# Index units placed by VectorE's room, and rotary partner rows without permutation matmuls

### What does this kernel compute?

```python
def rope(x, pos):                       # x1, x2: lower and upper half of the rows of a head
    ...
    return jnp.concatenate([x1 * cos - x2 * sin, x2 * cos + x1 * sin], axis=-1)

def partial_rope(x, pos):               # index heads: only 32 of 64 rows are turned
    return jnp.concatenate([rope(x[..., :IDX_ROPE_DIM], pos), x[..., IDX_ROPE_DIM:]], axis=-1)

def project(hn, pos, w_in, g_ik, b_ik):
    z = hn @ w_in
    ...
    q, k = rope(q, pos), rope(k, pos)
    qi = partial_rope(qi, pos)
    ki = partial_rope(layernorm(ki, g_ik, b_ik), pos)
    glu = cu[..., :CONV_CH] * jax.nn.sigmoid(cu[..., CONV_CH:])

def dsa_attend(q, qi, wi, q_pos, k, v, ki, k_pos, topk):
    logits = jnp.einsum('bthd,bsd->bths', qi, ki)
    score = jnp.einsum('bths,bth->bts', jax.nn.relu(logits), wi)
    score = jnp.where(causal, score, NEG)
    _, sel = lax.top_k(score, topk)
    ...                                 # softmax attention over the selected keys
```

### Which lines change?

In the plan, an up slot takes at most three index units (four for the last tile); for tiles 1 and 2 a unit is placed only where the room left covers its whole cost; and tile 1 starts with 15,000 ns less room. In the input projection the ten permutation products of each tile are gone. For the key and the queries ScalarE writes the partner rows, 32 partitions at a time, from the projection's bank into the auxiliary bank. For the index key and index queries VectorE forms them with a stream shuffle within groups of 32 partitions. TensorE now waits for these readers before it fills a bank again.

```diff
 OUT_PAIRS = KT_D // 2
+HALF_TURN = [(r + 16) % 32 for r in range(32)]
 UP_PAIRS = FT
...
 FIRST_UP = HALF_FT + 1
+SELECT_NS = 15000
...
     if kind == "up":
-        return 4700, 4
+        return 4700, 4 if g == 3 else 3
     if kind == "down":
...
-        left = 0
+        left = -SELECT_NS if g == 1 else 0
         for slot in slots(g, mine):
...
                     break
-                elif left <= 0 or not more or (step[0] == "index" and not units):
+                elif left <= 0 or not more:
+                    break
+                elif step[0] == "index" and (not units or g in (1, 2) and left < cost(step)):
                     break
...
         raw_full = sem("raw_ready")
-        aux_full = sem("aux_ready")
+        aux_full = sem("idx_key_mean_ready")
+        turned = sem("partner_rows_ready")
         aux_free = sem("aux_bank_free")
...
             n = Counts(pe)
-            item, sqs, aux, toks, su = [0], [0], [0], [0], [0]
+            item, sqs, toks = [0], [0], [0]
             mm = nc.tensor.matmul
...
-            def to_aux(t, ready, matrix, src):
-                pe.wait_ge(ready, n.next(ready))
-                pe.wait_ge(aux_free, n.next(aux_free))
-                mm(AUXB[aux[0] % 2][:, 0:t.n], mat[matrix], src, start=True, stop=True).then_inc(aux_full, 1)
-                aux[0] += 1
+            def key_mean(t, ready, value, bank, src):
+                pe.wait_ge(ready, value)
+                pe.wait_ge(aux_free, 7 * t.q + 3 - bank)
+                mm(AUXB[bank][:, 0:t.n], mat["mean64"], src, start=True, stop=True).then_inc(aux_full, 1)
...
                             pe.wait_ge(glu_done, 4 * t.q + j - 1)
+                        elif t.sample:
+                            pe.wait_ge(turned, 5 * t.q)
+                        elif not t.glu_first:
+                            pe.wait_ge(turned, 5 * t.q + 3 + 2 * j)
                         s = weights()
...
                     pe.wait_ge(l_read, blocks[4].logit0)
-                to_aux(t, raw_full, "swap64", RAW[:, 0, 0:t.n])
-                to_aux(t, raw_full, "mean64", RAW[:, 1, 0:t.n])
+                key_mean(t, raw_full, 10 * t.q + 2, 1, RAW[:, 1, 0:t.n])
                 for p in range(1, 5):
...
                         pe.wait_ge(glu_done, 4 * t.q + 4)
+                    if p == 2:
+                        pe.wait_ge(turned, 5 * t.q + 1)
+                    elif p > 2:
+                        pe.wait_ge(raw_full, 10 * t.q + 2 * p - 2)
                     group(t, banks[p % 2][0], s, 0, t.x1)
                     if p == 1:
-                        to_aux(t, var_in, "mean64", T3[:, 0:t.n])
+                        key_mean(t, var_in, t.q + 1, 0, T3[:, 0:t.n])
                     group(t, banks[p % 2][1], s, 1, t.x1)
-                    if p == 1:
-                        to_aux(t, kin_full, "swap32", RAW[:, 1, 0:t.n])
-                    else:
-                        for m in range(2):
-                            to_aux(t, raw_full, "swap32" if p <= 3 else "swap64", RAW[:, m, 0:t.n])
-                half = t.blocks // 2
-                for b in range(half):
-                    token_block(b)
-                for m in range(2):
-                    to_aux(t, raw_full, "swap64", RAW[:, m, 0:t.n])
-                for b in range(half, t.blocks):
+                for b in range(t.blocks):
                     token_block(b)
...
                     glu_pairs()
+                def partner(src, use, scale):
+                    if t.sample and use == 0:
+                        ac.wait_ge(l_read, blocks[4].logit0)
+                    ac.wait_ge(aux_free, 7 * q + max(use + 1, 2))
+                    for r in range(0, P, 32):
+                        ins = A.mul(AUXB[use % 2][r:r + 32, 0:w], src[r ^ 32:(r ^ 32) + 32, :], scale)
+                    ins.then_inc(turned, 1)
                 for m in range(2):
...
                     A.copy(RAW[:, m, 0:w], PP[m][:, 0:w]).then_inc(raw_full, 1)
+                    if m == 0:
+                        partner(PP[0][:, 0:w], 0, 1.0)
...
-                ac.wait_ge(aux_full, 12 * q + 3)
+                ac.wait_ge(aux_full, 2 * q + 2)
                 std(RS[:, 0, 0:w], AUXB[0][:, 0:w], 1.0, std_a)
...
                         ac.wait_ge(rope_done, 10 * q + 2 * p + m - 1)
-                        A.mul(RAW[:, m, 0:w], PP[2 * (p % 2) + m][:, 0:w], 1.0 if p <= 2 else 0.125)\
-                            .then_inc(raw_full, 1)
+                        src, scale = PP[2 * (p % 2) + m][:, 0:w], 1.0 if p <= 2 else 0.125
+                        A.mul(RAW[:, m, 0:w], src, scale).then_inc(raw_full, 1)
+                        if p > 2:
+                            partner(src, 2 * p + m - 3, scale)
                 def token_block(b):
...
             n = Counts(ve)
-            aux, ropes, tapped = [0], [0], {}
+            ropes, tapped = [0], {}
             W = nc.vector
...
-            def next_aux():
-                ve.wait_ge(aux_full, n.next(aux_full))
-                aux[0] += 1
-                return AUXB[(aux[0] - 1) % 2]
-            def rope(t, raw, table, dst):
+            def rope(t, raw, table, dst, use=None):
...
                 ropes[0] += 1
-                W.tensor_tensor(T1[:, 0:w], raw, t.rope[:, table, 0:w], ALU.mult)
-                S = next_aux()
-                W.tensor_tensor(T2[:, 0:w], S[:, 0:w], t.rope[:, table + 1, 0:w], ALU.mult).then_inc(aux_free, 1)
-                n.next(aux_free)
-                ve.wait_ge(aux_free, n.now(aux_free, 2))
+                sin = t.rope[:, table + 1, 0:w]
+                if use is None:
+                    W.stream_shuffle(T2[:, 0:w], raw, HALF_TURN).then_inc(dve_step, 1)
+                    W.tensor_tensor(T1[:, 0:w], raw, t.rope[:, table, 0:w], ALU.mult)
+                    ve.wait_ge(dve_step, n.next(dve_step))
+                    step(W.tensor_tensor(T2[:, 0:w], T2[:, 0:w], sin, ALU.mult))
+                else:
+                    W.tensor_tensor(T1[:, 0:w], raw, t.rope[:, table, 0:w], ALU.mult)
+                    ve.wait_ge(turned, n.next(turned))
+                    W.tensor_tensor(T2[:, 0:w], AUXB[use % 2][:, 0:w], sin, ALU.mult).then_inc(aux_free, 1)
+                    n.next(aux_free)
+                    ve.wait_ge(aux_free, n.now(aux_free, 2))
                 W.tensor_tensor(dst, T1[:, 0:w], T2[:, 0:w], ALU.add).then_inc(rope_done, 1)
...
                 ve.wait_ge(raw_full, n.next(raw_full))
-                rope(t, RAW[:, 0, 0:w], 0, t.kt[:, 0:w])
+                rope(t, RAW[:, 0, 0:w], 0, t.kt[:, 0:w], 0)
                 ve.wait_ge(raw_full, n.next(raw_full))
-                S = next_aux()
-                W.tensor_tensor(RAW[:, 1, 0:w], RAW[:, 1, 0:w], S[:, 0:w], ALU.subtract).then_inc(cen_full, 1)
+                ve.wait_ge(aux_full, 2 * q + 1)
+                W.tensor_tensor(RAW[:, 1, 0:w], RAW[:, 1, 0:w], AUXB[1][:, 0:w], ALU.subtract).then_inc(cen_full, 1)
                 ve.wait_ge(cen_full, q + 1)
-                n.next(aux_full)
-                aux[0] += 1
                 ve.wait_ge(std_a, n.next(std_a))
...
                         dst = (t.qi if p <= 2 else t.queries)[:, 2 * ((p - 1) % 2) + m, 0:w]
-                        rope(t, RAW[:, m, 0:w], 2 if p <= 2 else 0, dst)
+                        if p <= 2:
+                            rope(t, RAW[:, m, 0:w], 2, dst)
+                        else:
+                            rope(t, RAW[:, m, 0:w], 0, dst, 2 * p + m - 3)
                     if p == 1 and before is not None:
...
```

### What does the profiler show before the change?

The page is one execution under the profiler, slowest core; times in us unless marked ns, Lnnn a source line. Parts: engine busy times, 40 slices in busy tenths (PEclk is TensorE's granted clock), DMA queues, the critical chain, the costliest instruction groups (busy, mean ns, idle before and its releaser), DMA issues.

```text
span 4213.7 us, 40412 instructions
## 1 busy us (share of the span) xinstructions
PE 3945.9 (94%) x13224; PEld 2024.8 (48%) x13224; DVE 2656.3 (63%) x4869; ACT 1088.6 (26%) x2166; POOL 804.4 (19%) x1089
## 2 busy tenths in 40 slices
PE   8978898999989999999989999899989889999997
PEld 3643343444444444444444444344434447777775
DVE  6785868879764358897785449999788421321313
ACT  1124102212134123212155122212125541220211
POOL 5440005555000000000000009997000000000000
PEclk9969999999999999999999999999999999999999
DMA  4352124444221211122211212111220093112221
GB/s 146 121 141 71 60 70 138 139 148 151 93 101 41 70 60 67 61 77 75 71 57 36 70 60 80 48 68 67 78 69 9 1 268 112 60 64 71 70 80 52
DMA packets 157636, 349.76 MB, mean 83 GB/s; under 512 B 21488, under 2 KB 103920, under 8 KB 135824
## 3 DMA queue, kind: packets, MB, share of 16 engines
q1 hardware_dynamic: 124112, 274.74, 19.7%
q0 software_dynamic: 33344, 72.68, 6.0%
HBM read 334.33 MB, written 55.16 MB: 92 GB/s over the span
## 4 chain that ended last, share of the span: by engine, by line
PE 75%; DVE 18%; ACT 3%; issue 2%; DMA 1%; SPq 0%; POOL 0%; DVEq 0%; ACTq 0%; POOLq 0%
PE ps L1042 31%; PE ps L1040 16%; PE ps L1055 12%; DVE t_t L2186 6%; PE ps L1219 3%; PE ps L1259 3%; PE ps L1270 3%; PE ps L1103 2%; DVE arena L2454 1%; DVE arena L2141 1%; PE ps L1406 1%; DVE threshold_tried L2190 1%; PE ps L1079 1%; DVE arena L2243 1%; ACT arena L1659 1%
## 5 line engine op out<-in xcount | busy, mean ns | idle before, releaser
L1042 PE MATMUL ps<-arena,weight_ring 128*128 128x512 f32 x3936 | 1719.1, 597 | 13.4 <-DVE arena L1998 8.9
L1042 PEld LDWEIGHTS ps<-arena,weight_ring 128*128 128x128 f32 x3936 | 750.0, 191 | 973.2 <-issue 961.7
L2186 DVE TENSOR_SCALAR_CACHE_REDUCE t_t<-arena,threshold_tried 128x384 bf16<-128x384 f32 (+13 forms) x448 | 661.9, 1477 | 10.9
L1040 PE MATMUL ps<-arena,weight_ring 128*128 128x288 f32 x2592 | 635.9, 408 | 9.8 <-DVE arena L1998 9.2
L1040 PEld LDWEIGHTS ps<-arena,weight_ring 128*128 128x128 f32 x2592 | 495.2, 191 | 148.2 <-issue 10.8
L1055 PE MATMUL ps<-arena,weight_ring 128*128 128x512 f32 (+1 forms) x1360 | 522.0, 546 | 4.1 <-DVE arena L2076 3.5
L2454 DVE SCALAR_TENSOR_TENSOR arena<-arena,ffn_conv_w 128x512 f32<-128x512 f32 x352 | 281.2, 800 | 340.7 <-ACT ffn_carry L1919 245.8
L1055 PEld LDWEIGHTS ps<-arena,weight_ring 128*128 128x128 f32 x1360 | 253.4, 207 | 265.1 <-issue 259.7
L1903 ACT COPY arena<-ffn_carry 128x2 f32<-128x2 f32 x176 | 34.0, 193 | 1177.6 <-PE ps L1042 816.4
L2425 DVE TENSOR_TENSOR arena<-arena,ps 128x512 f32<-128x512 f32 (+1 forms) x96 | 67.4, 702 | 299.8 <-PE ps L1040 190.7
L982 POOL DMA_DIRECT2D out_y<-arena x3 | 2.7, 896 | 1290.3 <-DVE arena L1998 1129.6
(11 more groups left out here) (229 smaller groups left out, 3654.2 us busy)
## 6 DMA issues: line engine op xcount, KB each, us to landing
weight_ring<-in_w_pairs SPq DMA_DIRECT2D x165, 1024.0 KB, 4.9
weight_ring<-in_w_down SPq DMA_DIRECT2D x64, 704.0 KB, 4.1
gathered_k<-in_k_t POOLq DMA_DIRECT2D x256, 64.0 KB, 2.2
gathered_v<-in_v_t POOLq DMA_DIRECT2D x256, 64.0 KB, 2.2
arena<-gathered_k SPq DMA_DIRECT2D x64, 256.0 KB, 5.5
arena<-gathered_v SPq DMA_DIRECT2D x64, 256.0 KB, 3.3
arena<-in_x_t SPq DMA_DIRECT2D x8, 1024.0 KB, 9.1
gathered_idx<-in_idx_t POOLq DMA_DIRECT2D x256, 32.0 KB, 2.0
```

The lines of the kernel that those rows point to most:

```text
L1040: ins = mm(bank[:, half, :], w, src[:, half, :], start=start, stop=stop)
L1042: ins = mm(bank, w, src, start=start, stop=stop)
L2186: step(W.tensor_scalar(junk, S, TRY[:, :].bitcast(F32), 0.0, ALU.is_ge, ALU.add, accum_out=COUNT[:, :]))
```

### How long did it take before?

| what | value |
|---|---|
| time, median of 3 | 4215.19 us (4214.88 to 4216.58) |
| profiled execution: its own time | 4215.26 us |
| profiled execution: span | 4213.7 us |
| TensorE (PE) busy | 3945.9 us, 94% |
| VectorE (DVE) busy | 2656.3 us, 63% |
| ScalarE (ACT) busy | 1088.6 us, 26% |
| chain that ended last | PE 75%, DVE 18%, ACT 3%, issue 2% |

### What did the forecast say?

The prediction took TensorE, busy for 94% of the span, to bound the kernel. Its terms summed as 4215 - 34 - 2 - 16 - 4 + 4 = 4163 us, with a range of 4146 to 4182.

### Did it help?

Run time went down by 1.0%.

| | before | after |
|---|---|---|
| time, median of 4 | 4215.03 us (4213.47 to 4216.58) | 4171.35 us (4170.83 to 4172.77) |
| profiled execution, its own time and span | 4215.26, 4213.7 us | 4172.77, 4171.2 us |

The ratio is 0.9897, with a 95% interval of 0.988 to 0.9914: 43.7 us less.

The account below looks back on a forecast made before the run.

Parts of the forecast that it names:

- TensorE bounds the kernel, and its columns count nearly in full: Whole kernel: TensorE is busy 94% of the span, so matmul columns removed from it count nearly in full.
- 34 us from forty products in the prompt tiles: Prompt tiles' projections: forty permutation products leave TensorE at 0.86 us each, giving 34 us.
- 2 us for the sample's ten products: Sample tile's projection: ten permutation products, 64 columns wide, leave TensorE; an estimated 2 us saved.
- Partner copies of 2.4 us fit beside a group of 6.9 us: Projections: each ScalarE partner copy, four pieces at 0.6 us, fits beside a TensorE column group of 6.9 us.
- 16 us from holding back tile 1's index units: First up projections: holding index units back by 15 us removes TensorE idle times of 13.8 and 3.1 us, about 16 us.
- 4 us from fewer units to a slot in tile 2: Tile 2's index units: waits cost 8.2 us in all, and fewer units to a slot should save about 4.
- 4 us for all new waits: Whole kernel: an allowance of 4 us lost to new waits, work pushed into attention among them.

### Why was the prediction right, and which terms were off?

The main cause of the 43.7 us is that TensorE no longer runs ten permutation products in each of five projections. With the partner rows alone the kernel took 4183.22 us beside 4213.35, 30.1 us less; the plan alone brought 5.6 us, and 11.9 us on top of the partner rows. Putting as many products back whose results nobody reads took the changed kernel from 4171.35 to 4215.57 us, and the traces show 41.1 us of that in the projections. The two parts sum to 35.7 us against 43.7 together. The 8 us between are not explained; stretches that neither part touches differ by up to 4 us between kernels. And it was partly luck that the forecast came so near: terms wrong by 4 to 16 us cancel, as the end of this section adds up.

Point by point, as it was forecast:

- *TensorE bounds the kernel, and its columns count nearly in full.* Right. A product of 512 columns was priced at 0.86 us; put back without readers it cost 0.86 us, and ten of them lengthened each prompt tile's projection by 8.6 to 9.4 us.
- *34 us from forty products in the prompt tiles.* The worth was right, but only 18.4 us arrived: 8.2 in the first tile, then 4.2, 3.1 and 2.9. The term that swallowed the rest is the next but one.
- *2 us for the sample's ten products.* Far too little: the stage became 16.3 us shorter. With the products put back unread it grew by 5.8 us only, so 10.5 us are something else. In this projection each engine works on 64 columns and waits for the next. TensorE had waited 3.5 us there for VectorE's first gated product. VectorE was late with it: it had twice waited 3.35 us, at 144 and at 160 us, for query permutations that stood on TensorE behind two column groups. Those waits are gone with the permutations; the last wait of the stage is 4.2 instead of 5.9 us. The remaining 5 us fit a shorter stretch at 1.2 GHz: the index products at 187 us took 3.70 us for eight records before and 1.99 after. How the 10.5 us divide was read from the traces and not tried by itself.

The kernel before, one of VectorE's two waits and then TensorE's timeline in the sample's projection:

```profile
159.58 0.69 DVE L2052 TENSOR_TENSOR t_t<-ps,arena 128x512 f32<-128x512 f32 x1 [3.35 <-PE ps L1079]
...
183.68 3.57 PE L1055 MATMUL ps<-arena,weight_ring 128*128 128x64 f32 x16 [3.51 <-DVE arena L2076]
187.18 3.70 PE L1103 MATMUL ps<-arena 64*128 64x512 f32 x8
```

The changed kernel, TensorE's same two steps:

```profile
171.06 2.00 PE L1060 MATMUL ps<-arena,weight_ring 128*128 128x64 f32 x16
172.98 1.99 PE L1107 MATMUL ps<-arena 64*128 64x512 f32 x8
```

- *Partner copies of 2.4 us fit beside a group of 6.9 us.* The size was right, 2.29 us for four pieces, but the step fails at one of the five. The key's copies don't stand beside a group. They stand between a square root that ScalarE has to wait for and the copy of the index key's row, for which TensorE waits next. In tiles 1 to 3 that wait grew from 1.25 to 4.18 us, and the clock fell behind it. With that row copied first the kernel took 4156.32 us, 15.0 less, 14.1 of it in these three projections. The forecast compared the copy with the average work beside it and did not ask what follows it on the same engine.
- *16 us from holding back tile 1's index units.* Right in cause and size. TensorE's idle time in the stage fell from 25.5 to 10.3 us, and the stage gained 20.1 us, the rest being pace: its granted clock rose from 0.98 to 1.00. With the delay alone taken away the 13.8 us wait was back and the stage 14.7 us longer. One reading was off: the second wait, 3.1 us at 659 us, came after the selection had ended at 642 us; ScalarE was then at a table load and an activation of the feed-forward part.
- *4 us from fewer units to a slot in tile 2.* Wrong in sign: the forecast took fewer units in a slot for waits saved, and did not ask what VectorE's steps behind it would then hold up. The index waits went from 8.2 to 10.2 us, and VectorE's later steps made the gate wait 3.3 us: 4.7 us more in the stage. With tile 2's plan put back that stage was again as before, though the whole kernel's 4170.08 us can't be told from 4171.35.
- *4 us for all new waits.* Too little. Attention 1 alone took 6.9 us more. Its first wait grew from 1.57 to 6.75 us, since eight taps of 5.4 us had moved in front of the row maxima, and the clock fell behind it; with the delay of 15 us taken away the stage took 0.2 us less than before, and the kernel 4181.14 us.

The forecast of 4163 us was 8 us low. The misses cancel in part: about 14 us too little gain for the sample and 4 for the delay, against 16 too much in the prompt projections and up to 14 too little for what the plan costs later (4 forecast as gained and 4 as lost, 11.6 to 13.6 lost). The range held because of this cancelling as much as because of the main term.

### What carries over to other kernels?

Work moved from the limiting engine to a free one is cheap only where the free engine has nothing urgent behind it. Look at each place it is put, find the next instruction in that engine's queue, and see whether the limiting engine waits for it. Four copies of 2.3 us in all, in the wrong place, cost three times 4 to 5 us here.

Delaying filler steps to take away a wait moves the tail of the queue too. Before doing so, look at what the last of them will stand in front of. A limiting engine's wait costs more than its length where the clock falls behind it, so waits of 3 to 4 us are worth more attention than their sum suggests.

### What did the runs show of the hardware?

- A ScalarE copy from one bank to another over 32 partitions and 512 columns takes 561 ns, a copy of 128 partitions of the same width into the RAW row 580 ns: four pieces of 32 partitions take 2.29 us, about four times as long as the whole. The Trainium skill gives, in "ScalarE: Activation LUTs", section "What ACT_TABLE_LOAD costs", 186 ns and 0.833 ns per element of a lane for an ACTIVATE with immediate scale and bias on a tile of 128 partitions. An estimate from it is 612 ns for 512 columns; the trace has 561 ns for 32 partitions, 50 ns lower.
- A shuffle of 128 x 512 32-bit elements took 725 ns on VectorE, a product of two such tiles 692 ns.
- The lower clock also held while TensorE was recorded busy all the time. In the sample's projection of the changed kernel, with products of 64 columns, windows of 10 us show busy us, granted clock, DMA share and GB/s:

```profile
195.00:205.00 10.00, 10.00 (x49) 0.50 0.63 201
205.00:215.00 10.00, 10.00 (x48) 0.50 0.73 175
```

- Whether the clock falls behind a wait is not fixed by the length of the wait alone: behind 3.33 us the same 48 records took 23.8 us in one kernel, 22.5 in another and 20.8 in a third.
